# Residual rows and post-norm gain loaded earlier, into the dead places of the conv operands and the C table; thirteen late weight buffers

## The diff under test

`x_res` moves into the place of `c_sb` and `cv`, and its load is issued behind that of unit 60, after a wait of SyncE's queue for the convolution's last operation. `g_post` moves into the place of `c_nat`, and its two loads are issued behind that of unit 95, after a wait for ScalarE's last reading of `c_nat`. The place that both had holds two more weight buffers, thirteen in all. The first unit that is asked for earlier by this is 111, in a buffer free after unit 90 and not 91; from unit 112 on a load waits for a unit one or two earlier than before.

```diff
-RING, MORE, HI = 9, 11, 3
-RES_AT = N_TOP + 18
+RING, MORE, HI = 9, 13, 3
+RES_AT, GAIN_AT = 60, 95
...
-    x_res, n = place("x_res", [P, 2, N], F32, r_h + MORE * UW * 4)
-    g_post, n = place("g_post", [P, 2, N], F32, n)
-    z_gained, n = place("z_gained", [P, 2, N], F32, n)
+    z_gained, n = place("z_gained", [P, 2, N], F32, r_h + MORE * UW * 4)
...
-    c_nat = buf("c_nat", [P, 2, NQ, H])
+    r_c = region(2 * NQ * H * 4)
+    c_nat, _ = place("c_nat", [P, 2, NQ, H], F32, r_c)
+    g_post, _ = place("g_post", [P, 2, N], F32, r_c)
...
     cv, n = place("cv", [P, JT, CONV_ROWS], F32, n)
+    x_res, n = place("x_res", [P, 2, N], F32, r_cv)
+    assert n <= r_cv + 2 * JT * CONV_ROWS * 4
...
+    conv_done = sem("conv_done")
...
             if i == RES_AT:
-                sp.wait_ge(units_done, LAST[f"u{QUARTERS - 1}"] + 1)
+                sp.wait_ge(conv_done, 1)
                 sp.dma_start(x_res[:, :, :], own).then_inc(res_in, 16)
+            if i == GAIN_AT:
+                sp.wait_ge(c_padded, 2)
                 for h in range(2):
                     sp.dma_start(g_post[h * OWN:(h + 1) * OWN, :, :], norm_post_g[h].partition_broadcast(OWN)).then_inc(gain_in, 16)
...
-                    link(ins)
+                    if k < WIDTH - 1:
+                        link(ins)
+                    else:
+                        ins.then_inc(conv_done, 1)
+                        dve.wait_ge(conv_done, 1)
```

## The computation

```python
h = rms_norm(x, norm_pre_g)                       # x: 1 x 512 x 2048, float32
b_gate, c_gate, v, z_conv, u, z_ssm = split(h @ w_in)        # six blocks of 1024 columns
y_conv = b_gate * causal_dwconv(c_gate * v, conv_w, conv_b)  # width 3
y_conv = y_conv * silu(z_conv)
y_ssm = s5_branch(u, ...)    # diagonal complex scan over time, then gelu, then * sigmoid(y @ w_glu + b_glu)
y_ssm = y_ssm * silu(z_ssm)
mix = concatenate([y_conv, y_ssm])
x = x + rms_norm(mix @ w_out, norm_post_g)
```

## The kernel as it stood

| what | value |
|---|---|
| time, median of 2 runs | 288.86 us (288.19 to 289.52) |
| profiled execution: time; span of its slowest core (7) | 288.77 us; 287.0 us |
| spans of the 8 cores | 281.3 to 287.0 us |
| PE, DVE, ACT, POOL busy | 91%, 52%, 31%, 53% of the span |
| DMA moved | 78.63 MB, mean 274 GB/s |
| load of a weight unit, issue to landing (median) | 8.5 us |
| x_res issued at, g_post issued at (core 7) | 226.1 us, 226.7 us |
| PE waiting for weights after 120 us | core 7: none; core 1: 2.0 us in 6 waits |
| stretch 223 to 236 us, core 7: DMA share, GB/s | 1.00, 345 |

### Its profile

How to read it: one execution, slowest core, us unless ns; L and a number is a source line. 1 busy time by engine, 2 the same in 40 slices (tenths; PEclk the granted TensorE clock), 3 DMA queues, 4 the chain that set the end, 5 groups by cost and what they waited for, 6 DMA issues and landing times.

```text
span 287.0 us, 4982 instructions; the slowest of 8 cores (281.3 to 287.0 us)
## 1 busy us (share of the span) xinstructions
PE 261.9 (91%) x1904; PEld 146.0 (51%) x1904; DVE 149.9 (52%) x262; ACT 88.2 (31%) x146; POOL 153.0 (53%) x325
## 2 busy tenths in 40 slices
PE   0699999999999999899999999999999988698980
PEld 0154466672463746564665534565999534222320
DVE  0196884770200499906999182409990169811004
ACT  1376687420413500461102107247100322012300
POOL 0488888699989998999989709900000000000000
PEclk9999999999999999999999999999999999968885
DMA  6999999938997749299999899999699999999922
GB/s 144 310 326 331 321 349 339 311 95 254 311 295 219 238 134 279 86 266 264 299 328 278 272 293 320 336 343 345 218 264 327 328 341 257 378 309 342 330 109 74
DMA packets 21960, 78.63 MB, mean 274 GB/s; under 512 B 2608, under 2 KB 2736, under 8 KB 21936
## 3 DMA queue, kind: packets, MB, share of 16 engines
q1 hardware_dynamic: 21488, 77.87, 85.7%
q10 hardware_dynamic: 448, 0.45, 0.5%
HBM read 77.78 MB, written 0.52 MB: 273 GB/s over the span
## 4 chain that ended last, share of the span: by engine, by line
PE 66%; DVE 14%; POOL 12%; DMA 3%; issue 3%; ACT 1%; DVEq 0%; ACTq 0%; POOLq 0%
PE psum L1076 25%; PE psum L1093 14%; PE psum L1104 8%; PE psum L1136 5%; POOL prep L438 5%; DVE prod L884 3%; DMA par<-small 3%; POOL prep L456 3%; PE psum L1140 3%; PE psum L1235 3%; PE psum L1247 3%; DVE halves L886 2%; PE psum L1207 1%; PE psum L1221 1%; POOL prep L439 1%
## 5 line engine op out<-in xcount | busy, mean ns | idle before, releaser
L1093 PE MATMUL psum<-hx,w_hi 128*128 128x512 f32 x192 | 50.6, 409 | 1.2 <-DVE hx L770 0.8
L1136 PE MATMUL psum<-w_raw,h_own 128*32 128x512 f32 x256 | 41.7, 611 | 9.6 <-DMA w_raw<-weights 9.6
L1076 PE MATMUL psum<-w_raw,h_own 128*64 128x512 f32 x192 | 45.4, 602 | 0.0
L840 DVE TENSOR_TENSOR w_lo<-w_raw,w_hi 128x1024 fp32r<-128x1024 f32 x16 | 22.0, 1381 | 44.6 <-ACT w_hi L571 44.4
L1093 PEld LDWEIGHTS psum<-hx,w_hi 128*128 128x128 f32 x192 | 34.8, 191 | 18.5 <-issue 4.9
L1140 PE MATMUL psum<-w_raw,h_halo 128*32 128x512 f32 x128 | 31.7, 607 | 0.0
L571 ACT ACTIVATE w_hi<-w_raw 128x1024 fp32r<-128x1024 f32 x16 | 16.7, 1053 | 36.1 <-DMA w_raw<-weights 32.4
L884 DVE TENSOR_TENSOR prod<-v_sb,b_nat 128x512 f32<-128x512 f32 x16 | 20.0, 1293 | 14.9 <-ACT v_sb L664 14.5
L1093 PE MATMUL psum<-hx,w_lo 128*128 128x512 f32 x96 | 24.4, 393 | 1.1 <-DVE w_lo L840 1.1
L656 ACT ACTIVATE lam_t<-psum 128x512 f32<-128x512 f32 x16 | 9.3, 597 | 47.0 <-PE psum L1235 47.0
L1076 PEld LDWEIGHTS psum<-w_raw,h_own 128*64 128x64 f32 x192 | 12.1, 136 | 19.9 <-issue 19.6
(11 more groups left out here) (188 smaller groups left out, 396.6 us busy)
## 6 DMA issues: line engine op xcount, KB each, us to landing
w_raw<-weights SPq DMA_DIRECT2D x136, 512.0 KB, 8.5
xs<-window SPq DMA_DIRECT2D x8, 512.0 KB, 15.7
b_nat<-b_in SPq DMA_DIRECT2D x1, 512.0 KB, 17.9
c_nat<-c_in SPq DMA_DIRECT2D x1, 512.0 KB, 11.4
x_res<-own SPq DMA_DIRECT2D x1, 512.0 KB, 17.1
g_post<-norm_post_g SPq DMA_DIRECT2D x2, 256.0 KB, 16.7
result<-x_res SPq DMA_DIRECT2D x2, 128.0 KB, 2.5
result<-x_res ACTq DMA_DIRECT2D x2, 128.0 KB, 3.2
```

Source lines behind the costliest of these rows:

```text
L840: tt(w_lo[BUFFER[i]][:, :], w_raw[BUFFER[i]][:, :], w_hi[n % HI][:, :].bitcast(F32), sub).then_inc(w_lo_ready, 1)
L1076: ins = pe.matmul(psum[h * OWN:(h + 1) * OWN, bank, :], left, raw[:, h * N:(h + 1) * N], start=first, stop=last)
L1093: ins = pe.matmul(psum[:, U_BANK + m, :], (lo if w_part else hi)[:, at:at + P], hx[:, k, h_part, :], start=k == 0 and not h_part and not w ...
L1136: pe.matmul(psum[at:at + QTOK, bank, :], h_own[:, k, q * QTOK:(q + 1) * QTOK], raw[:, h * N:(h + 1) * N], start=k == 0, stop=k == KT - 1)
```

## A guess before measuring

The prediction took weight loads, only just ahead of PE, to bound the kernel at unit 77. On the slowest core 288.9 us plus 5 to 6.3, with up to 0.8 off, gave 294.4 us, range 291.2 to 297.4.

## On the chip

The kernel now needs 2.4% more time.

| | before | after |
|---|---|---|
| time, median | 289.31 us (10 runs, 287.31 to 290.15) | 296.79 us (11 runs, 294.28 to 320.81) |
| profiled execution: time; span of core 7, its slowest | 288.77 us; 287.0 us | 295.59 us; 293.8 us |
| spans of the 8 cores | 281.3 to 287.0 us | 286.6 to 293.8 us |

The kernel became slower: ratio 1.0242, 95% interval 1.0200 to 1.0284, which is 7.0 us on 289.3.

What follows compares the result with a forecast made beforehand.

Steps and rivals of the forecast that it cites:

- The stop and where it hits: SyncE's queue behind unit 60: no load from 140.8 us until the convolution ends at 152.3; PE loses about 4.5 us there.
- The size of the delay: Start of unit 77 on PE: at 183.1 to 184.4 us instead of 178.16, 5 to 6.3 us late.
- the restart of the loads: Rings behind unit 60: dry about 5.5 us plus a transfer's start; unit 61 lands near 157.5 us, unit 62 near 159.
- From unit 62 to unit 77: Loads after unit 62: fifteen at 1.55 to 1.63 us each bring unit 77 at 182 to 183.4 us.
- The clock: TensorE's granted clock around unit 61: the prediction gave it no term and no size.
- The order in the queue: SyncE's queue from 152.4 us: x_res goes first and takes 1.6 us, ahead of unit 61.
- The end: Kernel's tail: up to 0.8 us off on the slowest core; only cores such as core 1 wait for weights, 2.0 us.
- The extra buffers: Kernel's tail: two more buffers gain there, together with 1 MB less (3 us) among the last loads; no size of their own.

## Review

### Why the prediction was right in direction and near in total, with two terms wrong that partly cancel

The main cause of the slower kernel is the wait in SyncE's queue behind unit 60. The queue issues in order, and every later weight load stood behind a wait for the convolution: 12.9 us on the slowest core. With the residual rows asked for behind unit 70, when the convolution was over, the same kernel took 286.86 us against 288.57 for the kernel before (ratio 0.9937), where the change gave 1.0242: 3.05 points, 8.8 us of 289, hang on that place. With only the wait added to the kernel before, it took 294.21 us.

- **The stop and where it hits: right.** It was argued that unit 60's load would be the last one for over 11 us, that TensorE would first starve at unit 61, and that unit 77, which had no slack, would carry the delay on. The trace after shows the gap of 6.68 us ahead of unit 61, 1.79 us more ahead of unit 62, and unit 77 late.
- **The size of the delay: about half of what was measured.** 5 to 6.3 us were forecast at unit 77, 10.97 were measured on core 7. The term that failed is the restart of the loads. It was reckoned that the DMA engines would idle 5.5 us "plus the start of a transfer", and that unit 62 would land near 159 us. But the sixteen engines were already idle for 41% of 140 to 147 us, moved nothing from 147 to 153, and were busy only 0.33 of 153 to 157: 11.6 us in all. The convolution ended at 153.1 us and not at 152.3, the residual rows landed 5.3 us after their issue at 153.2, and unit 61 7.0 us after its own at 153.5. Unit 62 landed at 163.2 us, 4.2 us later than forecast.
- **From unit 62 to unit 77: right.** Fifteen loads at 1.55 to 1.63 us each were forecast, with the DMA engines full. They took 24.3 us, 1.62 us each, at a DMA share of 1.01 from 165 to 187.5 us, and unit 77 landed at 187.5. Its rounding alone takes 1.04 us more, so by its load it could start at 188.5 us, 10.4 us late. It started at 189.13, because ScalarE began the rounding at 188.04. That unit 77 had no slack was nearly so: before the change its load landed 0.8 us ahead of its rounding on core 7.
- **The clock: left out of the sum, and mostly hidden.** The granted clock was 1.00 until 157 us, then 0.71 and, at 161 to 165 us, behind 6.7 us without work, 0.50, the 1.2 GHz level. Unit 61 took 1.98 us for 1.08, and 16 products of unit 62 took 6.04 us for 3.92: 3.0 us. The two gaps (6.68 and 1.79 us) and this make 11.5 us on core 7, where the way from unit 56 to unit 77 grew by 11.8. But the 3.0 us don't come on top of what the loads cost, since both ways end at unit 77 within some 0.6 us of each other. With the clock at 1.00 and the same loads, unit 77 would have started at about 188.5 us and not at 189.13; that is an estimate from these rows. On five other cores unit 77 waited 0.2 to 0.8 us for its load, so there the loads held it too. No run separates the clock from the loads. The Trainium skill ("TensorE: Matmul & The Clock Gate", section "What's actually happening") says that a gate halves the array's clock or lets it through by how busy it has been; the 0.50 behind the gap agrees.
- **The order in the queue: right.** It was said that the residual rows would go first and hold up unit 61 by 1.6 us. With the wait kept and those rows moved behind unit 95, unit 77 was 7.6 us late on the mean of the cores, against 9.3 with them ahead: 1.7 us. The Trainium skill ("DMA: Bandwidth & Descriptors", section "Queues, rings and completion order") says that a DMA issued by SyncE is spread over up to sixteen rings and each DMA engine takes its ring in order; landings at 158.5 and 160.5 us for issues at 153.2 and 153.5 agree.
- **The end: too small a gain.** "Up to 0.8" was allowed for the slowest core, and nothing on core 7, which had no wait for weights there; only cores such as core 1 were said to wait, where six of the eight did, 0.2 to 2.0 us. The stretch from the first of its last 64 products to the row sums fell from 17.81 to 14.73 us, and on the mean of the cores from 17.1 to 14.9. On cores 0 to 5 waits for weights went (core 2 keeps 0.5 us of them). On cores 6 and 7 it is the clock: they had run these products at a granted clock of 0.81 in the profiled execution of the kernel before, 17.03 us without a gap where the trace after has 13.95. None of the other profiled runs has 17.03 us there, and whether the change did away with it or that execution met it by chance stays open.
- **The extra buffers: no gain that shows.** The forecast put the gain at the end down to 1 MB less among the last loads and to two more buffers, together. With the residual rows and the gain both asked for behind unit 95, the kernel took 285.93 us with thirteen buffers and 285.15 with eleven, against 288.57 before. The 1 MB taken out of the last loads is what pays.

So the forecast of 294.4 us stood 1.9 us under what the ratio gives (296.3). On core 7 the delay at unit 77 was underrated by some 5 us, and the gain behind it by some 3.5: 1.1 us between unit 77 and the last 64 products and 3.1 us from there on, for up to 0.8. That the two misses have opposite signs is luck, and it is why the total came near. The chances leaned the other way, too: 0.52 for a change within 2% and 0.46 for slower by more.

### What to carry to other kernels

A wait put into a queue that issues loads in order delays all loads behind it, so place a load behind a point that its wait has already passed: here ten units later turned 2.4% slower into 0.6% faster. Where the transfers behind such a stop run full, price it by the whole idle time of the transfer engines, the thin flow ahead of the stop and the slow first transfers behind it included (here 11.6 us idle for a unit 77 that was 11.0 us late). What the starved engine loses by its clock is not simply added: it counts only where it outlasts the wait for the next loads. Where transfers end the kernel, it is the bytes taken out of its last stretch that gain, not buffers.

### What the runs showed of the hardware

- Behind the stop the transfers came back slowly. On core 7 they moved 105 GB/s at 153 to 157 us and 273 at 157 to 161, with the engines counted busy 0.33 and 1.07; over 140 to 200 us before the change it was 312 GB/s. On core 0 it was 394 GB/s at 153 to 157 us, and the residual rows landed 3.6 us after their issue, for 5.3 on core 7. So the cores came back unlike each other: TensorE waited 1.7 us for unit 61 on core 0 and 6.7 us on core 7.
- Around gaps of 6.7 and 1.8 us of TensorE, 20 products took 3.0 us longer than before the change, at a granted clock down to 0.50 (0.71 at 157 to 161 us).
- In the profiled execution of the kernel before, cores 6 and 7 took 17.03 us for the last 64 products at a granted clock of 0.81, neither of the two levels, while cores 0 to 5 had 1.00 at 266 to 270 us and 0.2 to 2.0 us of waits for weights among the products. With the residual rows behind unit 70 all eight cores took 13.95 or 13.96 us: core 7 before was 1.22 times as long, and 1/0.81 is 1.23.
